# Peer query: the order in which its sixteen weight tiles are taken

### Which function is being tuned?

```python
def _peer(x, w_query, sub_keys, u_emb, v_emb):
    ...
    def block(xb):
        tb = xb.shape[0]
        qh = (xb @ w_query).astype(jnp.float32).reshape(tb, PEER_HEADS, 2, PEER_HALF)
        scores = jnp.einsum('thpc,hpnc->thpn', qh, keys32)
        val, idx = lax.top_k(scores, PEER_TOPK)
        ...
        u = u_emb[ids]
        act = jax.nn.gelu(jnp.einsum('ted,td->te', u, xb).astype(jnp.float32), approximate=False)
        w = (gate * act).astype(xb.dtype)
        return jnp.einsum('te,ted->td', w, v_emb[ids])
```

### Which lines change?

The query takes six tiles outside the ring first, then the ring's three, then the remaining seven. The host packs the tiles of `w_query` in the order that this needs; sizes, queues and the order of the transfers stay as they are.

```diff
+AHEAD_HELD = AHEAD_FREE + AHEAD_PICKED - 1
...
             for k in range(KC):
                 for s in range(HPC):
                     i = 2 * k + s // 2
+                    n = i - AHEAD_HELD
                     if s % 2 == 0:
-                        if i < in_ring:
-                            w_wait(pe, first + i)
-                        else:
+                        if 0 <= n < in_ring:
+                            w_wait(pe, first + n)
+                        elif n == in_ring:
                             pe.wait_ge(ahead_in, 16 * AHEAD)
-                    w = ring[:, (first + i) % RING, :] if i < in_ring else ahead[1 + i - in_ring]
+                    if i < AHEAD_HELD:
+                        w = ahead[1 + i]
+                    else:
+                        w = ring[:, (first + n) % RING, :] if n < in_ring else ahead[1 + i - in_ring]
                     last = nc.tensor.matmul(strip(0, s, 512), xpv[:, k, :], w[:, (s % 2) * 512:(s % 2 + 1) * 512],
                                             start=(k == 0), stop=(k == KC - 1), tile_position=(0, s * OWN))
-                    if s % 2 and i < in_ring:
+                    if s % 2 and 0 <= n < in_ring:
                         last.then_inc(tile_done, 1)
...
-    out[first:first + in_ring] = query[0:in_ring]
+    out[first:first + in_ring] = query[AHEAD_HELD:AHEAD_HELD + in_ring]
     out[total] = w_out[7]
-    out[total + 1:] = query[in_ring:]
+    out[total + 1:] = np.concatenate([query[:AHEAD_HELD], query[AHEAD_HELD + in_ring:]])
```

### What did one profiled run look like?

One profiled execution on the slowest core, in us unless ns is written; L12 is line 12 of the kernel. 1 busy time (PEld: TensorE's weight loads), 2 busy tenths in 40 slices (PEclk: granted clock), 3 DMA queues, 4 the chain that ended last, 5 costly groups with the idle time before them and its releaser, 6 DMA issues.

```text
span 1009.4 us, 14211 instructions; the slowest of 8 cores (996.9 to 1009.4 us)
## 1 busy us (share of the span) xinstructions
PE 844.0 (84%) x5610; PEld 703.0 (70%) x5610; DVE 690.4 (68%) x1198; ACT 463.5 (46%) x816; POOL 122.5 (12%) x123
## 2 busy tenths in 40 slices
PE   6999999999999989889999999999998988810000
PEld 5877578999999889657667899999987856300000
DVE  4585457777777888755335677777778485297778
ACT  5464345555555556775554555555555444010000
POOL 0000000000000027300000000000001001058781
PEclk9999999999999999999799999999999999755555
DMA  9455034666656636262004655555555754559995
GB/s 284 142 172 182 1 119 130 183 184 186 187 187 187 186 91 180 85 208 64 1 1 148 198 183 183 186 186 187 187 166 191 252 184 137 182 168 331 319 333 184
DMA packets 48194, 173.22 MB, mean 172 GB/s; under 512 B 5520, under 2 KB 6672, under 8 KB 47744
## 3 DMA queue, kind: packets, MB, share of 16 engines
q1 hardware_dynamic: 36096, 128.28, 40.2%
q0 software_dynamic: 11232, 40.90, 12.2%
q10 hardware_dynamic: 800, 3.14, 1.0%
HBM read 171.12 MB, written 0.13 MB: 170 GB/s over the span
## 4 chain that ended last, share of the span: by engine, by line
PE 63%; DVE 13%; POOL 8%; ACT 7%; DMA 4%; issue 3%; POOLq 0%; SPq 0%; ACTq 0%; DVEq 0%
PE ps L622 11%; PE ps L609 11%; PE ps L610 10%; PE ps L611 10%; POOL arena L1779 8%; PE ps L648 7%; DVE ring_lo L589 3%; DMA ring<-stream 3%; DMA arena<-peer_v,ids 1%; PE ps L1077 1%; ACT ps L1512 1%; PE ps L1051 1%; ACT early_hi L582 1%; PE ps L877 1%; PE ps L1364 1%
## 5 line engine op out<-in xcount | busy, mean ns | idle before, releaser
L609 PE MATMUL ps<-ffn_x_hi,ffn_hi 128*128 128x256 f32 x704 | 198.4, 282 | 2.2 <-DVE ffn_x_lo L477 2.2
L610 PE MATMUL ps<-ffn_x_lo,ffn_hi 128*128 128x256 f32 x704 | 198.5, 282 | 0.0
L611 PE MATMUL ps<-ffn_x_hi,ring_lo 128*128 128x256 f32 x704 | 198.3, 282 | 0.0
L589 DVE TENSOR_TENSOR ring_lo<-ring,ffn_hi 128x1024 fp32r<-128x1024 f32 x132 | 157.5, 1221 | 0.0
L582 ACT ACTIVATE ffn_hi<-ring 128x1024 fp32r<-128x1024 f32 x132 | 138.6, 1053 | 38.8 <-PE ps L622 38.8
L609 PEld LDWEIGHTS ps<-ffn_x_hi,ffn_hi 128*128 128x128 f32 x704 | 133.2, 189 | 4.7 <-issue 3.0
L610 PEld LDWEIGHTS ps<-ffn_x_lo,ffn_hi 128*128 128x128 f32 x704 | 132.7, 188 | 1.8
L611 PEld LDWEIGHTS ps<-ffn_x_hi,ring_lo 128*128 128x128 f32 x704 | 133.1, 189 | 0.0
L1419 ACT ACTIVATE arena<-ps,prm 128x256 f32<-128x256 f32 x88 | 49.7, 565 | 137.0 <-PE ps L611 136.8
L1393 PE MATMUL ps<-x,cst 128*32 128x256 f32 x16 | 1.9, 634 | 117.1 <-DVE x L2390 117.1
L589 DVE TENSOR_TENSOR ring_lo<-ring,early_hi 128x1024 fp32r<-128x1024 f32 x53 | 69.1, 1310 | 42.8 <-ACT early_hi L582 42.6
(11 more groups left out here) (556 smaller groups left out, 1886.9 us busy)
## 6 DMA issues: line engine op xcount, KB each, us to landing
ring<-stream SPq DMA_DIRECT2D x238, 512.0 KB, 4.4
arena<-stream POOLq DMA_DIRECT2D x9, 512.0 KB, 7.2
prm<-params SPq DMA_DIRECT2D x1, 1124.0 KB, 12.7
cst<-consts SPq DMA_DIRECT2D x1, 1033.0 KB, 16.3
x<-x_in ACTq DMA_DIRECT2D x2, 512.0 KB, 5.2
arena<-keys ACTq DMA_DIRECT2D x1, 1024.0 KB, 8.6
x<-stream POOLq DMA_DIRECT2D x2, 512.0 KB, 5.7
early<-stream POOLq DMA_DIRECT2D x2, 512.0 KB, 15.1
```

The lines of the kernel that those rows point to most:

```text
L589: nc.vector.tensor_tensor(ring_lo[:, n % RING, :], ring[:, n % RING, :], W_HI[name][tile % HI].bitcast(F32), ALU.subtract).then_inc(lo_ok, 1)
L609: nc.tensor.matmul(ps[:, bank, 0:width], w_hi[:, c, :], x_hi[:, c, :], start=(c == 0), stop=False)
L610: nc.tensor.matmul(ps[:, bank, 0:width], w_hi[:, c, :], x_lo[:, c, :], start=False, stop=False)
L611: last = nc.tensor.matmul(ps[:, bank, 0:width], w_lo[:, c, :], x_hi[:, c, :], start=False, stop=(c == KC - 1))
```

### What were the times without the change?

| what | value |
|---|---|
| median of 3 runs | 1014.73 us (1014.2 to 1014.81) |
| profiled execution, its own time | 1011.24 us |
| its span, slowest core (core 0) | 1009.4 us |
| spans of cores 0 to 7 | 1009.4, 1005.0, 1005.6, 1003.6, 1005.6, 999.0, 996.9, 1008.5 us |
| busy: PE, DVE, ACT, POOL | 84%, 68%, 46%, 12% of the span |
| chain that ended last: PE, DVE, POOL, ACT, DMA | 63%, 13%, 8%, 7%, 4% |

### Did it help?

New time over old: 0.9957, so close to no change.

Five runs of the changed kernel gave a median of 1009.47 us (1008.18 to 1010.70) beside 1014.73 us: the medians lie 5.3 us apart. The ratio on record is 0.9957, 95% interval 0.9941 to 0.9973, so 4.4 us less (2.7 to 6.0). A second series of both kernels, taken later, gave 0.9966 (0.9945 to 0.9988), 3.4 us less (1.2 to 5.6). So 5.3 us belongs to one pair of medians, and the gain is better put at 3.4 to 4.4 us. Ratios and averages leave out the executions that one die made slow at a lower clock.

What follows compares the result with a forecast made beforehand. The slowest core was taken as bound by the wait for the ring, then the query's matmuls. Savings of 4.8 us at full clock or 1.7 at half gave about 3.7: 1014.7 less 3.7 is 1011.0 us, range 1009.0 to 1013.6.

Steps and rivals of the forecast that it cites:

- The path runs through the wait for the ring and then the query's products: Slowest core, query: waits on the transfer into the ring until 873.84 us, then runs 56 matmul records, 8.11 us.
- Six tiles start at half clock, at 0.8 us each: Start of the query: six moved tiles and the ring's first two take 6.4 us at half clock, ending near 873.2 us.
- The third ring tile still ends the wait: Query, slowest core: early tiles end before this tile's arrival, so eight tiles remain behind it instead of 14.
- About 3.7 us: Saving in the query, most of eight last tiles at full clock; 4.8 us if all at full, 1.7 us at half.
- The way to the other side: the clock stays low through the search behind the query: Query and expert search: half clock saves 1.7 us, search takes 2.5 us longer, about 1015.5 us; slower given 0.04.
- The rival, that the kept clock is nearly all of the gain: Query, theory set up for the experiments: the clock no longer falling in the wait gives nearly all; no chance given.

### Why the prediction held in direction and size, and where its steps missed

The main cause of the gain (4.4 us in the first series, 3.4 us in the second) is the one that was forecast: the query's products for six tiles that were in memory already left the stretch behind the last tile of the ring and run while TensorE waited for the ring. With the new order kept but the query started only when the ring was in, the kernel was 0.29% slower than before (interval 0.00 to 0.58%): the whole gain hangs on what is done in the wait. The second part is the clock, which that work keeps up. It fell to half in the wait of the old order on seven of eight cores; with the change it stayed at 1.00 on all eight in one profile and on six of eight in a second.

The size of each, from the point where the ring's third tile is in: 14 tiles took 8.13 us on the slowest core before, part of it at half clock; 14 tiles took 6.28 us with the clock at 1.00, both on the one core before that kept it and where the wait was filled with spare products of the same shape; the eight that are left with the change took 3.70 us. So 1.85 us are the clock and 2.58 us the moved work, 4.43 us in all, on cores that wait for the ring to the end. Averages over the eight cores tell the same in four profiles whose ring was equally late (its third tile landed 4.5 to 4.7 us after the query's input). From the input to the copy of the result they took 12.55 us in the old order, 11.30 us in the old order with spare products in the wait, 10.18 us with three tiles taken ahead of the ring, and 9.06 us with all six; in all but the third, two cores stood at a clock of 0.81 for part of it.

Point by point:

- *The path runs through the wait for the ring and then the query's products.* Right for the cores that wait, and no stretch behind it took the gain back: the rest of the kernel took 126.6 us on average before and 127.2 us after, within the spread of the cores.
- *Six tiles start at half clock, at 0.8 us each.* This step missed. The row it rested on showed the clock falling in the idle time just behind the input, and took the fall as given. With products beginning 0.06 us after the input, the clock was 1.00 through the whole query on all eight cores of the profile, and six tiles took 2.6 us instead of 4.8. What the clock is worth was measured apart: with the spare products ahead of the input left out, the new order came to the query at half clock and took 8.8 to 9.7 us instead of 7.2. The Trainium skill, "TensorE: Matmul & The Clock Gate", section "HAM oscillation — how this bites in real kernels", says that matmuls in short groups with transfer waits between them keep dropping the clock, and advises to do the work at hand before waiting; the trace agrees, 0.50 in the waits of the old order against 1.00 after.
- *The third ring tile still ends the wait.* Half missed. The forecast took the wait of the slowest core, where the tile landed 7.0 us after the input, and expected the other cores to wait "similarly, though some less"; in the same profile it landed 2.7 to 7.3 us after it, and on three cores sooner than the 3.4 us that the eight tiles ahead of it take at full clock. In the profile after, a real wait was left on one core (9.50 us from input to copy); on five cores the ring was in before TensorE came to it and the 16 tiles ran through in 7.2 us, and two more lost at most 0.6 us. In a second profile of the changed kernel four cores of eight still waited, and on one of them the clock fell to half and the stage took 12.3 us. When the ring is in early, the floor is 7.2 us, and nothing more is to be had from the order.
- *About 3.7 us.* The first series gave 4.4 us (2.7 to 6.0; the medians lie 5.3 us apart) and the second 3.4 us (1.2 to 5.6); 3.7 lies in both. The forecast shared the eight last tiles between half and full clock; they ran at full clock, so the sum was some 0.7 us small on cores that wait (4.43 us measured). It was too large for cores where the ring is in early: the quickest core before took 9.52 us and could gain 2.3 us down to the 7.2 us of 16 tiles without a wait. The two misses pull opposite ways, so that the time of the whole kernel came so near to the forecast is in part luck.
- *The way to the other side: the clock stays low through the search behind the query.* It did not. Where the clock did fall, in one core of the second profile, it cost about 2 us and was not enough to turn the gain round.

The rival, that the kept clock is nearly all of the gain, fell by two runs. With the old order and spare products of the same shape in the wait, the clock stayed up and yet 14 tiles were left behind the ring, 6.28 us in place of 3.70; taken on the same chip, that kernel averaged 1012.0 us and the changed one 1008.6 us. (Its ratio to the kernel before, 0.9991 with an interval of 0.9968 to 1.0015, does not decide this by itself.) And with the new order begun at half clock, a core whose third ring tile landed 4.1 us after the input took 8.90 us, where one with the tile as late took 12.68 us in the old order, the clock having fallen on both. Keeping the clock up by useless work pays only as far as that work fits into the wait; useful work costs nothing there. How the time of the whole kernel splits between the two parts is not settled, since the intervals are about 0.4% wide; the split above is that of single cores.

### What carries over to other kernels?

Where an engine takes a list of tiles in a free order and some of them come late, let it take what is in memory first: the work moves under the transfer, and TensorE can keep its clock as well (here on 14 of 16 cores in two profiles). Before counting such a gain, look on every core how long the wait is, and take the floor (all tiles without a wait) as the limit; and read the gain by the stage on each core, since the span of the slowest core in one profile (0.8 us shorter here) can hide or invent it.

### What was not expected of the hardware?

The clock fell under spare work in one place where it did not fall under the query's. With three 128x256 products put at the head of the wait in the old order, 0.06 us behind the input, four cores of eight fell to 0.50 in the next 2 us although TensorE was busy for 1.14 of 1.20 us; with four-strip products of 512 columns at the same place, the query's own in three profiles and spare ones in a fourth, it did not fall to 0.50 in the first 3 us on any of the 32 cores. What made the difference was not tried.

On the slowest core before, the ring's third tile was released well after its bytes had moved: the transfer engines were at 0.93 until 871.9 us and at 0.01 from there, and TensorE went on at 873.84 us.

```profile
870.60:871.90 1.30, 1.21 (x4) 0.19 (x4) 0.00 (x0) 0.00 (x0) 0.00 (x0) 0.50 0.93 375
871.90:873.80 1.90, 0.71 (x2) 0.00 (x0) 0.00 (x0) 0.00 (x0) 0.00 (x0) 0.50 0.01 4
```

That is 1.9 us of the wait with almost no byte moving. It is not the rule: from the end of the last packet in the ring's queue to the landing of this tile the trace has 1.7 us on this core and 0.3 to 0.8 us on the other seven. The Trainium skill, "DMA: Bandwidth & Descriptors", section "Anatomy of one DMA — SWDGE (gpsimd) path", puts the fixed cost of a transfer at about 2.0 us, most of it the confirmation that the last byte has landed; it tells this of transfers issued by GpSimd, and for these transfers, issued by SyncE, the trace has that size on one core of eight only. Why this core differs is not known.
